# A recurrent and an attention layer on eight cores: differences moved to GpSimd, chunk matrices and powers by halves of a bank, work moved at three seams

## The diff under test

All differences of the mixed inputs go to GpSimd, which made only those of the first block; VectorE makes the mixes alone. The two tiles of low-rank weights change places with three token tiles, so that they no longer lie over the input, and their small loads are issued later. The chunk matrices and the powers are computed, evicted and awaited by halves of four chunks, each half in one PSUM bank, and the order of TensorE, ScalarE, VectorE and GpSimd in a slot is rearranged. At the seam from the output projection to the first feed-forward layer, the products and updates of the third block move into the layer, and those of the fourth move to later steps of it; the scaling of the second half starts at step 21 instead of 28. At the start of attention, the scaling for the second block and its keys and values move two steps into the loop. In the last down-projection of a layer, one half of the tokens is finished before the other, and at the end of the kernel VectorE makes three of each eight outputs without GpSimd. The diff, cut to its core:

```diff
-    la = A(8 * 288, BF16).rearrange("p (k f) -> p k f", k=8)
-    lb = A(8 * 288, BF16).rearrange("p (k f) -> p k f", k=8)
+    tok = [A(1536, BF16).rearrange("p (x n i) -> p x n i", x=3, n=8) for _ in range(3)]
     wd2a2 = A(1024, BF16)
...
+    la = A(8 * 288, BF16).rearrange("p (k f) -> p k f", k=8)
+    lb = A(8 * 288, BF16).rearrange("p (k f) -> p k f", k=8)
+    tok += [A(1536, BF16).rearrange("p (x n i) -> p x n i", x=3, n=8) for _ in range(2)]
+    at_raw = k.wtop
...
-        def matrices_b(u):
+        def matrices_b(u, z):
+
             b, r = bt[u % 2], ar[u % 5]
             w.wait_ge(v_bt, u + 1)
             w.wait_ge(g_A, u + 1)
             w.wait_ge(v_r, u + 1)
-            w.wait_ge(a_X, 5 * u)
-            w.wait_ge(v_T, 5 * u)
-            for n in range(8):
+            w.wait_ge(a_X, 10 * u - 1 + z)
+            for n in range(4 * z, 4 * z + 4):
                 for h in range(2):
                     ins = e.matmul(AB[hs[h], n * 128:(n + 1) * 128], b[hs[h], CS[n]], r[hs[h], n, :, :], start=True, stop=True)
             ins.then_inc(p_ab, 1)
+
+        def matrices_n(u):
+            b, r = bt[u % 2], ar[u % 5]
+            w.wait_ge(v_bt, u + 1)
+            w.wait_ge(g_A, u + 1)
+            w.wait_ge(v_T, 5 * u)
             for n in range(8):
                 for h in range(2):
                     ins = e.matmul(BC[hs[h], CS[n]], r[hs[h], n, 0, :], b[hs[h], CS[n]], start=True, stop=True)
             ins.then_inc(p_mn, 1)
-        def matrices_k(u):
+        def matrices_k(u, z):
             w.wait_ge(g_kt, u + 1)
-            w.wait_ge(v_ab, u + 1)
-            for n in range(8):
+            w.wait_ge(v_ab, 2 * u + z + 1)
+            for n in range(4 * z, 4 * z + 4):
                 for h in range(2):
                     ins = e.matmul(AB[hs[h], n * 128:(n + 1) * 128], kt[u % 2][hs[h], CS[n]], ar[u % 5][hs[h], n, :, :], start=True, stop=True)
             ins.then_inc(p_ak, 1)
-        def power(u, s):
+        def power(u, s, z):
...
+                w.wait_ge(a_X, 10 * u + 2 * s - 3 + z)
                 X, XT = XX[(s - 1) % 2][:, 0], XX[(s - 1) % 2][:, 1]
-            for n in range(8):
+            for m in range(4):
+                n = 4 * z + m
                 for h in range(2):
                     if s < 5:
-                        e.matmul(AB[hs[h], n * 64:(n + 1) * 64], XT[hs[h], n, :], X[hs[h], n, :], start=True, stop=True)
-                    ins = e.matmul(AB[hs[h], 512 + n * 64:512 + (n + 1) * 64], X[hs[h], n, :], XT[hs[h], n, :], start=True, stop=True)
+                        e.matmul(AB[hs[h], z * 512 + m * 64:z * 512 + (m + 1) * 64], XT[hs[h], n, :], X[hs[h], n, :], start=True, stop=True)
+                    ins = e.matmul(AB[hs[h], z * 512 + 256 + m * 64:z * 512 + 256 + (m + 1) * 64], X[hs[h], n, :], XT[hs[h], n, :], start=True, stop=True)
             ins.then_inc(p_X, 1)
...
+            if b: matrices_b(u, 0)
             if a: logits(v)
-            if b: matrices_b(u)
+            if b: matrices_n(u)
+            if b: matrices_b(u, 1)
             if u >= 3: variance(u - 3)
             if a: key(v, 0)
             if ch: step_w(s)
             if a: key(v, 1)
             if a: key(v, 2)
-            if b: matrices_k(u)
+            if b: matrices_k(u, 0)
             if a: key(v, 3)
             if a: receptance(v, 0)
-            if a: receptance(v, 1)
+            if b: matrices_k(u, 1)
             if ch: step_u(s)
             if a: key_norm(v)
+            if b: power(u, 1, 0)
+            if a: receptance(v, 1)
             if ch: step_s(s)
-            if b: power(u, 1)
+            if b: power(u, 1, 1)
             if u >= 3: output_scale(u - 3)
+            if b: power(u, 2, 0)
             if a: receptance(v, 2)
             if ch: step_w(s + 1)
+            if b: inverse(u, 2)
+            if b: power(u, 2, 1)
+            if ch: step_y(s)
+            if ch: step_u(s + 1)
+            if a: gate(v)
             if a: receptance(v, 3)
-            if b: power(u, 2)
-            if a: gate(v)
-            if b: inverse(u, 2)
-            if ch: step_u(s + 1)
-            if ch: step_y(s)
-            if b: power(u, 3)
+            if b: power(u, 3, 0)
+            if ch: step_s(s + 1)
+            if b: power(u, 3, 1)
+            if b: inverse(u, 3)
             if a: key_scale(v)
-            if b: inverse(u, 3)
-            if ch: step_s(s + 1)
-            if b: power(u, 4)
+            if b: power(u, 4, 0)
+            if b: power(u, 4, 1)
+            if b: inverse(u, 4)
             if ch: step_w(s + 2)
             if ch: step_y(s + 1)
             if ch: step_u(s + 2)
-            if b: inverse(u, 4)
             if a: value(v, 0)
+            if ch: step_s(s + 2)
             if a: value(v, 1)
             if a: value(v, 2)
-            if b: power(u, 5)
-            if ch: step_s(s + 2)
+            if a: value(v, 3)
+            if a: bonus(v)
+            if b: power(u, 5, 0)
             if b: inverse(u, 5)
-            if a: value(v, 3)
+            if a: value_tokens(v)
+            if ch: step_w(s + 3)
+            if b: power(u, 5, 1)
             if ch: step_y(s + 2)
-            if a: bonus(v)
-            if ch: step_w(s + 3)
             if ch: step_u(s + 3)
-            if a: value_tokens(v)
             if b: inverse(u, 6)
             if a: key_tokens(v)
+            if a and v % 8 == 7 and v < 31: hidden(v // 8 + 1, v + 1)
             if ch: step_y(s + 3)
             if ch: step_s(s + 3)
...
-        def powers(u, s):
-            w.wait_ge(p_X, 5 * u + s)
+        def powers(u, s, z):
+            w.wait_ge(p_X, 10 * u + 2 * s - 1 + z)
             w.wait_ge(p_T, 5 * u + max(s - 2, 0))
-            if s < 5:
-                e.activation(XX[s % 2].rearrange("p x n s -> p (x n s)"), AB[:, :], AF.Copy).then_inc(a_X, 1)
-            else:
-                e.activation(XX[s % 2][:, 1], eight(AB[:, 512:1024]), AF.Copy).then_inc(a_X, 1)
+            lo, x = (0, 0) if s < 5 else (256, 1)
+            e.activation(XX[s % 2][:, x:, 4 * z:4 * z + 4, :], AB[:, z * 512 + lo:(z + 1) * 512].rearrange("p (x n s) -> p x n s", n=4, s=64),
+                         AF.Copy).then_inc(a_X, 1)
...
+            if b: powers(u, 1, 0)
+            if b: powers(u, 1, 1)
             if ch: step_w(s + 1)
-            if b: powers(u, 2)
+            if b: powers(u, 2, 0)
             if ch: step_u(s + 1)
-            if b: powers(u, 3)
+            if b: powers(u, 2, 1)
+            if b: powers(u, 3, 0)
+            if b: powers(u, 3, 1)
+            if b: powers(u, 4, 0)
+            if b: powers(u, 4, 1)
...
-            def delta(kk):
-                e.tensor_tensor(xx[kk % 2], hT[:, kk, prev], hT[:, kk, cur], ALU.subtract).then_inc(v_xx, 1)
-
             w.wait_ge(v_h, 8 * tg + 8)
-            if tg > 0:
-                delta(0)
             for kk in range(8):
-                if tg > 0 and kk + 1 < 8:
-                    w.wait_ge(v_mix, 8 * tg + kk)
-                    delta(kk + 1)
-                if tg == 0:
-                    w.wait_ge(g_xx, kk + 1)
-                else:
-                    w.wait_ge(v_xx, 8 * tg + kk - 7)
+                w.wait_ge(g_xx, 8 * tg + kk + 1)
...
-        def matrices_k(u):
-            w.wait_ge(p_ak, u + 1)
-            e.tensor_tensor(ak[u % 4], AB[:, :].rearrange("p (n t) -> p n t", n=8), akm, ALU.mult).then_inc(v_ak, 1)
+        def matrices_k(u, z):
+            w.wait_ge(p_ak, 2 * u + z + 1)
+            e.tensor_tensor(ak[u % 4][:, 4 * z:4 * z + 4, :], AB[:, z * 512:(z + 1) * 512].rearrange("p (n t) -> p n t", n=4), akm, ALU.mult).then_inc(v_ak, 1)
...
-        def first_delta(kk):
-
-            w.wait_ge(v_mix, kk - 1)
-            e.tensor_tensor(xx[kk % 2], hT[:, kk, 0:512], hT[:, kk, 1:513], ALU.subtract).then_inc(g_xx, 1)
+        def delta(tg, kk):
+
+            w.wait_ge(v_h, 8 * tg + 8)
+            w.wait_ge(g_kb, 8 * tg)
+            w.wait_ge(g_kt, 8 * tg)
+            w.wait_ge(v_bt, 8 * tg)
+            w.wait_ge(v_rkr, 8 * tg)
+            if kk >= 2:
+                w.wait_ge(v_mix, 8 * tg + kk - 1)
+            e.tensor_tensor(xx[kk % 2], hT[:, kk, tg * 512:tg * 512 + 512], hT[:, kk, tg * 512 + 1:tg * 512 + 513], ALU.subtract).then_inc(g_xx, 1)
...
+            if u >= 3: output(u - 3)
+            if a and v % 8 == 7 and v < 31:
+                for kk in range(8):
+                    delta(v // 8 + 1, kk)
             if ch: step_s(s + 3)
-            if a: chunk_decay(v)
+            if u == NU - 1: out_weights()
...
+            if hf == 1 and oc == 7:
+                for g in range(2):
+                    for kk in range(22):
+                        if g == 1 and kk == 12: down_stat(l, hf, 6)
+                        if g == 1 and kk == 18: down_stat(l, hf, 7, 0, 1)
+                        ins = e.matmul(down_bank(hf, oc, g), wdn[oc % 2][:, kk, :], G[:, kk, g * 512:(g + 1) * 512],
+                                       start=kk == 0, stop=kk == 21)
```

(139 more changed lines are left out.)

61 lines of the change are left out of this document (29 added, 32 removed).

## The program it belongs to

```python
# layer 0: RWKV-7 time mixing, 16 heads of 64; layer 1: sliding-window attention with sinks
xx = shift(x) - x                                  # difference to the token before
xr, xw, xk, xv, xa, xg = [x + xx * mu[i] for i in range(6)]
r, k, v = xr @ w_rkv[0], xk @ w_rkv[1], xv @ w_rkv[2]
def step(S, inp):                                  # scan over 2048 tokens
    sa = einsum('bhij,bhj->bhi', S, a_t)
    S = S * d_t + outer(sa, b_t) + outer(v_t, k_t)
    return S, einsum('bhij,bhj->bhi', S, r_t)
# every layer:
x = x + rms_norm(mixer(rms_norm(x, g0)), g1)
x = x + rms_norm(conv_ffn(rms_norm(x, g2)), g3)    # D 1024, 2 x 2816 hidden, conv width 3, gelu gate
```

## The kernel as it stood

| what | before |
|---|---|
| time, median of 3 runs | 2471.5 us (2470.93 to 2475.26) |
| the profiled execution: its time, and its span on the slowest core | 2479.39 us, 2477.9 us |
| PE busy | 2014.6 us (81%) |
| DVE busy | 1548.6 us (62%) |
| ACT busy | 1128.2 us (46%) |
| POOL busy | 1045.0 us (42%) |

### One profiled run, no edit

The page is one execution under the profiler, slowest core; times in us unless marked ns, Lnnn a source line. Parts: engine busy times, 40 slices in busy tenths (PEclk is TensorE's granted clock), DMA queues, the critical chain, the costliest instruction groups (busy, mean ns, idle before and its releaser), DMA issues.

```text
span 2477.9 us, 61676 instructions; the slowest of 8 cores (2455.0 to 2477.9 us)
## 1 busy us (share of the span) xinstructions
PE 2014.6 (81%) x23587; PEld 1081.7 (44%) x23840; DVE 1548.6 (62%) x2247; ACT 1128.2 (46%) x1754; POOL 1045.0 (42%) x1052
## 2 busy tenths in 40 slices
PE   4577677767777777497999999968888799999993
PEld 1345455545554455343444444434444344444441
DVE  5565766676567566259781695277767587439824
ACT  4355455545554555164641455224546455234411
POOL 3334354534543545346440573170433354228514
PEclk7798899988998898598999999989999899999997
DMA  6121021201211111142444456310001044446542
GB/s 176 33 41 28 15 42 28 41 15 29 41 28 27 29 28 24 35 149 51 77 71 71 73 95 140 68 30 6 1 1 18 14 77 69 73 74 128 88 81 80
DMA packets 48111, 136.15 MB, mean 55 GB/s; under 512 B 8112, under 2 KB 8112, under 8 KB 46544
## 3 DMA queue, kind: packets, MB, share of 16 engines
q0 software_dynamic: 38320, 99.76, 23.9%
q1 hardware_dynamic: 9504, 32.43, 3.8%
HBM read 223.53 MB, written 8.39 MB: 94 GB/s over the span
## 4 chain that ended last, share of the span: by engine, by line
PE 44%; DVE 5%; issue 3%; ACT 3%; DMA 1%; POOL 1%; DVEq 0%; ACTq 0%; POOLq 0%
PE pp L1116 20%; PE pp L1130 12%; PE pp L1213 2%; PE pp L1278 2%; PE pp L1193 2%; ACT arena L1429 1%; PE pp L1247 1%; DVE arena L1578 1%; DVE arena L1545 1%; DMA arena<-w_down 1%; PE pp L1233 1%; DVE arena L1600 1%; DVE arena L1584 1%; DVE arena L1552 1%; PE pp L1164 1%
## 5 line engine op out<-in xcount | busy, mean ns | idle before, releaser
L1116 PE MATMUL pp<-arena 128*128 128x512 bf16 x2761 | 609.8, 380 | 19.0 <-DVE arena L1545 10.9
L1116 PEld LDWEIGHTS pp<-arena 128*128 128x128 bf16 x2816 | 275.0, 98 | 352.3 <-issue 25.9
L1750 POOL TENSOR_TENSOR arena<-arena 128x1024 bf16<-128x1024 f32 x88 | 221.3, 2514 | 243.9 <-DVE arena L1556 124.6
L1374 ACT ACTIVATE arena<-pp,par_sb 128x1024 f32<-128x1024 f32 x176 | 211.3, 1202 | 235.1 <-PE pp L1116 228.7
L1130 PE MATMUL pp<-arena 128*128 128x512 bf16 x1380 | 310.3, 382 | 7.3 <-DMA arena<-w_down 5.7
L1552 DVE SCALAR_TENSOR_TENSOR arena<-pp,par_sb,arena 128x1023 f32<-128x1023 f32 x176 | 225.1, 1279 | 102.9 <-ACT arena L1374 102.3
L265 PE MATMUL pp<-arena 128*128 128x512 bf16 x674 | 215.2, 438 | 65.1 <-DVE arena L694 33.6
L1554 DVE SCALAR_TENSOR_TENSOR arena<-pp,par_sb,arena 128x1022 f32<-128x1022 f32 x176 | 225.5, 1281 | 18.7 <-DVE arena L1552 0.5
L1130 PEld LDWEIGHTS pp<-arena 128*128 128x128 bf16 x1408 | 138.2, 98 | 175.4 <-issue 12.1
L894 POOL TENSOR_TENSOR arena<-arena 128x128 f32<-128x128 f32 x128 | 53.5, 418 | 355.2 <-DVE arena L778 355.1
L1573 DVE COPY arena<-pp 128x512 f32<-128x512 f32 x64 | 41.2, 686 | 254.3 <-PE pp L1130 254.3
(11 more groups left out here) (230 smaller groups left out, 4176.9 us busy)
## 6 DMA issues: line engine op xcount, KB each, us to landing
arena<-w_up POOLq DMA_DIRECT2D x176, 256.0 KB, 4.8
arena<-w_rkv POOLq DMA_DIRECT2D x32, 768.0 KB, 7.8
arena<-w_down POOLq DMA_DIRECT2D x32, 704.0 KB, 6.4
arena<-x SPq DMA_DIRECT2D x8, 2048.0 KB, 21.8
y<-arena SPq DMA_DIRECT2D x32, 256.0 KB, 3.2
arena<-w_q SPq DMA_DIRECT2D x16, 256.0 KB, 3.9
arena<-w_o_rwkv POOLq DMA_DIRECT2D x1, 2048.0 KB, 13.9
arena<-w_kv SPq DMA_DIRECT2D x8, 256.0 KB, 5.0
```

The source lines that it names most:

```text
L1116: ins = e.matmul(pair(hf, n)[:, g * 512:(g + 1) * 512], wup[slot(n)][:, kk, :], hF[hf][:, kk, g * 512:(g + 1) * 512], start=kk == 0, stop= ...
L1374: e.activation(cv[n % 4], pair(hf, n), AF.Identity, bias=cb(l, ch), scale=cw(l, 2, ch)).then_inc(a_cv, 1)
L1750: e.tensor_tensor(G[:, i, :], cv[b], cv[b + 1], ALU.mult).then_inc(g_G, 1)
```

## Expected

No single limit: TensorE waits here and there for other engines in the chunk loop and is nearly always busy in feed-forward. Gains of 12 + 7 + 7 - 3 + 10 + 5 = 38 us give 2433 us, range 2400 to 2463 us.

## On the chip

Slower: a run takes 1.2% more time than it did.

The changed kernel is slower: its time is 1.012 times the time before, with a 95% interval of 1.0102 to 1.0138, so some 30 us more. In four of its six runs one die of the chip showed a lower granted clock and took longer, so the ratio rests on the other two runs and the profile of the changed kernel is read on its undisturbed die, cores 0 to 3.

A forecast was written before the change was run, and what follows sets the result against it.

The forecast's parts named there:

- the one on the loop: Recurrence's chunk loop: evicting powers in halves frees TensorE earlier, a net 0.3 us less per unit, 10 us over 32 units.
- slack there: ScalarE in the chunk loop: four split powers add about 1.4 us of work per unit, which its spare time absorbs.
- the way to a slower time: Chunk loop: split evictions and new order add 1 us per unit, 32 us, other seams return 20: 2484 us; slower 0.10.
- Three seams of the recurrence: Three later block changes: eight subtractions taken off VectorE at each shorten the projections' wait for mixing, about 4 us each, 12 us.
- The start of attention: Attention's longest wait for scaled inputs, 12.9 us: moving its scaling and keys gains about 7 us, VectorE's work being unchanged.
- The seam to the first feed-forward layer: First up-projections: updates and products leave their path, about 7 us gained, some 3 us lost in the layer's first fifteen steps.
- The end: Kernel's end: ten GpSimd-VectorE pairs instead of sixteen, six outputs by VectorE alone, and earlier statistics of one half: 5 us gained.

## Afterwards

### Why the prediction was wrong

The forecast was 38 us faster, to 2433 us; the kernel got about 30 us slower.

**The step that failed** was the one on the loop: "I count a net 0.3 us less per unit, 10 us over 32 units". It was worked out from the split evictions alone, with "slack there" on ScalarE. The rearranged order of four engines in a slot, which is as much a part of the diff, stood in the sum at nothing; only the way to a slower time named it. The loop became 40.2 us longer in 27 slots, 1.5 us per slot.

**The main cause is the new order on ScalarE and VectorE, not the split:** with the key's square first on ScalarE and VectorE in its old order, and everything else as changed, the 27 slots took 770.4 us instead of 819.4, and 779.2 before. An operation that waits holds up what stands behind it on its engine: in one slot the square's input was ready at 415.75 us, and the square started at 417.44, behind two operations of which the first had waited.

- ScalarE now has the two decay exponentials ahead of the key's square. The first waits 1.53 us for VectorE's scan, the square comes after both, and TensorE's key norm, a small matmul of that square, waits 2 us per slot, 53.9 us in 27 slots on one core. With the square alone moved ahead again, the stretch fell from 819 to 798.5 us and the kernel's ratio from 1.012 to 1.005. With the exponentials put ahead of the square in the kernel before, and nothing else, its loop became 22 us longer (ratio 1.010).
- VectorE now masks the transposed matrix behind its scan, directly ahead of the second chunk matrix, where it did so ahead of the scan; and it has the first factor, which waits for TensorE's inverse, ahead of its own four small operations of the key norm. TensorE's first power then waits for the masked second matrix, 29.9 us in 27 slots with the square first; the small operations come later and fall into GpSimd's products. With VectorE's old order as well as the square first, that wait was 14.8 us, the stretch fell on to 770.4 us and the kernel was faster than before, ratio 0.985 (0.976 to 0.993). Which of VectorE's two moves costs more was not run.
- VectorE's new order alone keeps the loop long: with the exponentials at their old place on ScalarE and GpSimd's order undone, the key norm's wait was gone (6.8 us on one core) and the stretch still took 821.0 us; with VectorE's old order beside them it took 753.9 us.
- With all four old orders and the split kept, the stretch took 778.6 us, as before, and the kernel 0.997 of the time before. So the split, the differences on GpSimd and the seams are not what slows it. Nor do they shorten the loop by themselves: of the 22 us that the forecast counted there, for the mixing and the halves, 0.6 us came.
- TensorE's own new order seems good: with it, but the old orders on VectorE and GpSimd and the exponentials at their old place on ScalarE, the stretch took 753.9 us, against 778.6 us with all four old orders. These two kernels also differ in smaller moves on ScalarE, so that the 25 us are not shown to be TensorE's alone. The new orders on ScalarE, VectorE and GpSimd are coupled, though: with the exponentials alone put back, the kernel took 1.018 of the time before, since GpSimd's new order needs them early: TensorE's inverse then waited 48.3 us for GpSimd on one core.

Part of the loss is clock: of the 39 us on one core, 15.5 are busy time of the same matmuls, 625.1 instead of 609.6 us, at a granted clock of 0.88 instead of 0.90; the rest is idle time, 191.4 instead of 167.9 us. With the square first and VectorE's old order the clock was 0.92, the busy time 598.4 and the idle time 165.4 us. The clock was lower where TensorE idled more; no run changes the one without the other.

**Three seams of the recurrence, 12 us forecast, 3.0 us measured.** The projections' wait for the mixing went from 23.1 to 20.1 us in the loop of one core. VectorE was rid of 24 differences of 690 ns, 16.6 us, but the 72 mixes beside GpSimd's differences took 937 instead of 745 ns, 13.8 us more. The mechanism was right, the size was not: the price of running GpSimd beside VectorE, which the forecast used for the end of the kernel, was left out here. The trace of the kernel before had it: in the first block, where GpSimd made the differences already, 6 of the 24 mixes took 1.52 us and the others 0.74.

**The start of attention, 7 us forecast, 4.1 us measured.** The keys' wait for scaled inputs fell by 12.8 us on one core, and the stretch of attention by 4.1 us. Of the difference 5.8 us came back a little later: the first transposition of attention's outputs waits 6.7 us for VectorE, where it waited 0.9 before, which fits VectorE having the same work as before.

**The seam to the first feed-forward layer, 7 us won and 3 lost forecast; 4.6 won and 7.1 lost measured.** The sign of the sum was wrong: updates in the first steps of the layer make VectorE's convolution late, and the up-projections wait 13.4 us in 8 places for it, from step 8 on, where they waited 1.4 us before. The second feed-forward layer got the earlier scaling without moved updates, and its up-projections of the same half became 3.6 us shorter instead of 7.1 longer.

**The end, 5 us forecast, 5.2 us measured**, and 4.5 us that were not forecast came from the stretch with the second feed-forward layer, 3.6 of them in the half just named. That its earlier scaling gives them was not run by itself.

**The named way to a slower time**, with a chance of 0.10, had the right place and came near the size, "1 us per unit through ScalarE's queue", measured 1.5. It named the new order, but beside the split evictions and GpSimd's differences, which the runs clear, and it did not name VectorE's order.

### What to carry to other kernels

When a change rearranges the queues of several engines, price the order itself: for each operation that moved ahead, ask what it waits for and who stands behind it. Here one operation that waited 1.5 us ahead of the one TensorE needed made TensorE wait 2 us in every round, and cost the loop some 0.8 us a round, though its engine was busy for only 52% of the loop. Test the new orders engine by engine and in pairs, since one engine's order may be right only with another's: here VectorE's new order and one move on ScalarE had to be undone before the rest of the change paid.

### What the runs showed of the hardware

Some operations of VectorE on 8 columns last until GpSimd's operation under way is done: in the changed kernel a cast of 128x8 took 1.24 us and ended 0.02 us after the product that had started beside it, and the subtraction behind it took 1.05 to 1.12 us in the 19 slots where it fell into a product and 0.17 us in the others. Not all are held: a reciprocal of the same size took 0.20 us in every slot of the changed kernel, each time begun beside an operation of GpSimd. The Trainium skill, "SBUF — State Buffer", section "Who interferes with whom", says that VectorE shares its second pair of SBUF ports with GpSimd, and that the one that issues first has the pair for a whole instruction while the other is stopped, not slowed by a share. The cast agrees with it.

A mix of 512 columns took 745 ns alone and 937 ns on average when GpSimd made differences beside it; the average hides that 18 of the 72 took 1.52 us, started while a difference was under way, and the others 0.74 us.

An eviction by ScalarE of 1024 columns took 1022 ns, of 512 took 595 ns and of 256 took 385 ns, so splitting one of 1024 in two cost 0.17 us and not the 0.36 us that another kind of eviction of 512 columns (691 ns, which also reads a parameter) had suggested.
